# Tracking a shared scratch buffer by 1024-byte pages in place of barriers between stages

### Which function is being tuned?

```python
for l in range(2):                       # DEPTH 2, D 1024, 2048 tokens per core
    h = _rmsnorm(x, mix_norm_g[l])
    p = h @ w_in[l]
    hq, hff, hfb, hi, hg, nq, nk, nv, ca, cg = jnp.split(p, split_idx, axis=-1)
    y_hg = _hgrn2(hq, hff, hfb, hi, hg, lbs[l], hg_norm_g[l])   # 4 heads, chunkwise gated recurrence, both directions
    y_na = _neighbourhood_attention(nq, nk, nv, na_rpb[l])      # 4 heads, 8 x 16 neighbourhood on a 32 x 64 grid
    y_cv = _conformer_conv(ca, cg, conv_w[l], conv_b[l], conv_ln_g[l], conv_ln_b[l])  # GLU, depthwise 31, channel norm, swish
    mixed = jnp.concatenate([y_hg, y_na, y_cv], axis=-1)
    x = x + mixed @ w_out[l]
    h = _rmsnorm(x, ffn_norm_g[l])
    gt, up = jnp.split(h @ w_gate_up[l], 2, axis=-1)            # FFN 2816
    x = x + (jax.nn.silu(gt) * up) @ w_down[l]
return _rmsnorm(x, final_norm_g)
```

### What does the change do?

A helper `pages` turns every access pattern on BIG into the list of 1024-byte pages that its byte range touches, from its lowest to its highest byte in a partition. All helpers, and the operations recorded directly, add these pages to their reads and writes, beside the logical names, which stay. All ten barriers (one in the lower bounds, four in each of two layers, one before the final normalisation) are taken out. Some memsets also get a cost figure for the scheduler. Left out of the diff are the same edit to the other helpers (act, tt, ts, cp) and to a memset that is not part of the full program.

```diff
+        PAGE = 1024
+
+        def pages(*aps):
+            out = []
+            for ap in aps:
+                if ap is None or isinstance(ap, (int, float)):
+                    continue
+                if ap.tensor.name != "BIG":
+                    continue
+                esz = mybir.dt.size(ap.dtype)
+                dims = [list(d) for d in ap.ap]
+                pstep = int(dims[0][0])
+                lo = (int(ap.offset) % pstep) * esz
+                ext = 0
+                for st, cnt in dims[1:]:
+                    ext += (int(cnt) - 1) * abs(int(st))
+                hi = lo + (ext + 1) * esz
+                for k in range(lo // PAGE, (hi - 1) // PAGE + 1):
+                    out.append(("pg", k))
+            return out
...
         def dma(q, out, in_, slot, reads=(), writes=(), nobar=False):
             nbytes = fsz(out) * int(out.shape[0]) * 4
-            return P.op(q, lambda e: e.dma_start(out=out, in_=in_), reads, writes, dma_slot=slot, nobar=nobar,
-                        cost=nbytes / 330e3)
+            return P.op(q, lambda e: e.dma_start(out=out, in_=in_), list(reads) + pages(in_), list(writes) + pages(out),
+                        dma_slot=slot, nobar=nobar, cost=nbytes / 330e3)
 
         def mm(out, lhsT, rhs, start, stop, reads, writes, **kw):
-            return P.op("pe", lambda e: e.matmul(out, lhsT, rhs, start=start, stop=stop, **kw), reads, writes,
-                        cost=0.05 + fsz(rhs) / 1600.0)
+            return P.op("pe", lambda e: e.matmul(out, lhsT, rhs, start=start, stop=stop, **kw),
+                        list(reads) + pages(lhsT, rhs), writes, cost=0.05 + fsz(rhs) / 1600.0)
 
         def tr(out, in_, ident, reads, writes):
-            return P.op("pe", lambda e: e.transpose(out, in_, ident), reads, writes, cost=0.12)
+            return P.op("pe", lambda e: e.transpose(out, in_, ident), list(reads) + pages(in_), writes, cost=0.12)
...
         def stt(out, in0, scalar, in1, op0, op1, reads, writes):
             return P.op("dve", lambda e: e.scalar_tensor_tensor(out=out, in0=in0, scalar=scalar, in1=in1,
-                                                                 op0=op0, op1=op1), reads, writes,
+                                                                 op0=op0, op1=op1),
+                        list(reads) + pages(in0, scalar, in1), list(writes) + pages(out),
                         cost=ecost("dve", fsz(out)) + 0.06)
...
         def lower_bounds():
-            P.barrier()
...
         def conv_mixer(layer):
-            P.barrier()
...
             for c in range(CH):
-                P.op("pool", lambda e, c=c: e.memset(ub[:, c, 0:16], 0.0), (), [("u", c, -1)])
-                P.op("pool", lambda e, c=c: e.memset(ub[:, c, 16 + T:2080], 0.0), (), [("u", c, 4)])
+                P.op("pool", lambda e, c=c: e.memset(ub[:, c, 0:16], 0.0), (), [("u", c, -1)] + pages(ub[:, c, 0:16]))
+                P.op("pool", lambda e, c=c: e.memset(ub[:, c, 16 + T:2080], 0.0), (),
+                     [("u", c, 4)] + pages(ub[:, c, 16 + T:2080]))
...
         def na_mixer(layer):
-            P.barrier()
...
-            P.op("pool", lambda e: e.memset(SCR[:, 2048:6144], 0.0), (), ["Kbd"])
-            P.op("pool", lambda e: e.memset(VTbd_flat, 0.0), (), ["VTbd"])
+            P.op("pool", lambda e: e.memset(SCR[:, 2048:6144], 0.0), (), ["Kbd"] + pages(SCR[:, 2048:6144]), cost=3.5)
+            P.op("pool", lambda e: e.memset(VTbd_flat, 0.0), (), ["VTbd"] + pages(VTbd_flat), cost=3.5)
...
         def hgrn2_head(layer, h):
-            if h == 0:
-                P.barrier()
...
-                P.op("pool", lambda e, ho=ho: e.memset(ho["kkx_flat"], 0.0), (), [("kkx", ho["i"])])
+                P.op("pool", lambda e, ho=ho: e.memset(ho["kkx_flat"], 0.0), (), [("kkx", ho["i"])] + pages(ho["kkx_flat"]),
+                     cost=1.0)
...
                 P.op("dve", lambda e: e.tensor_tensor_scan(out=C_, data0=scm, data1=B_, initial=0.0,
-                                                          op0=ALU.mult, op1=ALU.add), [nB, "kf"], [nC], cost=1.25)
+                                                          op0=ALU.mult, op1=ALU.add), [nB, "kf"] + pages(B_), [nC] + pages(C_), cost=1.25)
...
         def out_proj(layer):
-            P.barrier()
...
         def final_out():
-            P.barrier()
```

More of the change, by code:

```diff
@@ L340, in act @@
             return P.op("act", lambda e: e.activation(out=out, in_=in_, func=func, scale=scale, bias=bias, **kw),
-                        reads, writes, cost=ecost("act", fsz(out)))
+                        list(reads) + pages(in_, bias if not isinstance(bias, float) else None),
+                        list(writes) + pages(out, accum_out), cost=ecost("act", fsz(out)))
         def tt(eng, out, in0, in1, op, reads, writes):
-            return P.op(eng, lambda e: e.tensor_tensor(out=out, in0=in0, in1=in1, op=op), reads, writes,
-                        cost=ecost(eng, fsz(out)))
+            return P.op(eng, lambda e: e.tensor_tensor(out=out, in0=in0, in1=in1, op=op),
+                        list(reads) + pages(in0, in1), list(writes) + pages(out), cost=ecost(eng, fsz(out)))
         def ts(eng, out, in0, s1, op0, reads, writes, s2=None, op1=None):
@@ L349, in ts @@
                 return P.op(eng, lambda e: e.tensor_scalar(out=out, in0=in0, scalar1=s1, scalar2=None, op0=op0),
-                            reads, writes, cost=ecost(eng, fsz(out)))
+                            list(reads) + pages(in0, s1), list(writes) + pages(out), cost=ecost(eng, fsz(out)))
             return P.op(eng, lambda e: e.tensor_scalar(out=out, in0=in0, scalar1=s1, scalar2=s2, op0=op0, op1=op1),
-                        reads, writes, cost=ecost(eng, fsz(out)))
+                        list(reads) + pages(in0, s1, s2), list(writes) + pages(out), cost=ecost(eng, fsz(out)))
         def stt(out, in0, scalar, in1, op0, op1, reads, writes):
             return P.op("dve", lambda e: e.scalar_tensor_tensor(out=out, in0=in0, scalar=scalar, in1=in1,
-                                                                 op0=op0, op1=op1), reads, writes,
+                                                                 op0=op0, op1=op1),
+                        list(reads) + pages(in0, scalar, in1), list(writes) + pages(out),
                         cost=ecost("dve", fsz(out)) + 0.06)
@@ L360, in cp @@
             if eng == "act":
-                return P.op("act", lambda e: e.copy(out=out, in_=in_), reads, writes, cost=ecost("act", fsz(out)))
-            return P.op(eng, lambda e: e.tensor_copy(out=out, in_=in_), reads, writes, cost=ecost(eng, fsz(out)))
+                return P.op("act", lambda e: e.copy(out=out, in_=in_), list(reads) + pages(in_),
+                            list(writes) + pages(out), cost=ecost("act", fsz(out)))
+            return P.op(eng, lambda e: e.tensor_copy(out=out, in_=in_), list(reads) + pages(in_),
+                        list(writes) + pages(out), cost=ecost(eng, fsz(out)))
         wslot_ctr = [0]
@@ L877, in build_program @@
         if stage in ("conv", "na", "hg"):
-            P.op("pool", lambda e: e.memset(BIG[:, 0:KC * T], 0.0), (), mixall)
+            P.op("pool", lambda e: e.memset(BIG[:, 0:KC * T], 0.0), (), mixall + pages(BIG[:, 0:KC * T]))
         for layer in range(nlayers):
```

### What does the profiler show before the change?

One profiled execution on the slowest core, in us unless ns is written; L12 is line 12 of the kernel. 1 busy time (PEld: TensorE's weight loads), 2 busy tenths in 40 slices (PEclk: granted clock), 3 DMA queues, 4 the chain that ended last, 5 costly groups with the idle time before them and its releaser, 6 DMA issues.

```text
span 2616.2 us, 35070 instructions; the slowest of 8 cores (2603.8 to 2616.2 us)
## 1 busy us (share of the span) xinstructions
PE 2122.1 (81%) x10956; PEld 980.8 (37%) x10956; DVE 1131.6 (43%) x2047; ACT 1049.0 (40%) x2058; POOL 175.3 (7%) x190
## 2 busy tenths in 40 slices
PE   5867876677678999999968687677676989999997
PEld 2322333333333444444323233343333434444444
DVE  4333548668655111111153344867768341111114
ACT  4233557667644110111043355767767141101103
POOL 0001000000000110010100100000000001001100
PEclk8988997887889999999979899887787999999998
DMA  8200202021014676565412002022011145646563
GB/s 183 21 0 16 21 1 20 2 21 17 1 17 47 67 79 74 65 81 77 61 24 21 16 1 21 1 21 21 1 17 17 23 54 71 89 64 81 68 86 137
DMA packets 199076, 111.67 MB, mean 43 GB/s; under 512 B 44528, under 2 KB 194160, under 8 KB 198896
## 3 DMA queue, kind: packets, MB, share of 16 engines
q0 software_dynamic: 192992, 89.14, 28.1%
q1 hardware_dynamic: 5904, 20.28, 2.3%
HBM read 190.15 MB, written 8.39 MB: 76 GB/s over the span
## 4 chain that ended last, share of the span: by engine, by line
PE 60%; DVE 14%; ACT 12%; issue 9%; DMA 4%; DVEq 0%; ACTq 0%; SPq 0%; POOL 0%; POOLq 0%
PE ps L330 58%; ACT BIG L340 9%; DVE BIG L344 5%; DVE BIG L355 4%; ACT BIG L361 3%; DVE hT L355 2%; PE ps L334 2%; DMA WB<-w_down 1%; DVE xT L344 1%; DMA BIG<-x 1%; DVE BIG L650 1%; DMA WB<-w_gate_up 1%; DVE BIG L362 1%; DVEq L224 0%; DVE BIG L351 0%
## 5 line engine op out<-in xcount | busy, mean ns | idle before, releaser
L330 PE MATMUL ps<-hT,WB 128*128 128x512 bf16 x4480 | 1164.8, 399 | 142.4 <-DVE BIG L344 75.3
L330 PEld LDWEIGHTS ps<-hT,WB 128*128 128x128 bf16 x4480 | 444.0, 101 | 705.0 <-issue 275.5
L330 PE MATMUL ps<-BIG 128*128 128x128 bf16 (+7 forms) x2440 | 467.5, 284 | 191.8 <-ACT BIG L361 55.6
L340 ACT ACTIVATE BIG<-ps 128x512 f32<-128x512 f32 x416 | 246.4, 595 | 830.6 <-PE ps L330 715.4
L340 ACT ACTIVATE BIG<-BIG 128x512 f32<-128x512 f32 (+8 forms) x932 | 492.7, 546 | 191.4 <-DVE BIG L355 57.7
L330 PE MATMUL ps<-BIG,WB 128*128 128x512 bf16 x1920 | 430.9, 382 | 23.1 <-DVE xT L344 12.8
L330 PEld LDWEIGHTS ps<-BIG 128*128 128x128 bf16 x2440 | 221.4, 106 | 443.0 <-issue 373.3
L344 DVE TENSOR_TENSOR BIG<-BIG,ps 128x512 bf16<-128x512 f32 (+1 forms) x240 | 164.5, 686 | 480.4 <-PE ps L330 479.3
L330 PEld LDWEIGHTS ps<-BIG,WB 128*128 128x128 bf16 x1920 | 185.0, 98 | 265.5 <-issue 55.7
L344 DVE TENSOR_TENSOR xT<-xT,ps 128x512 f32<-128x512 f32 x128 | 84.6, 686 | 360.8 <-PE ps L330 360.8
L344 DVE TENSOR_TENSOR BIG<-BIG 128x512 f32<-128x512 f32 (+3 forms) x298 | 195.1, 667 | 81.8 <-ACT BIG L340 64.5
(11 more groups left out here) (42 smaller groups left out, 724.2 us busy)
## 6 DMA issues: line engine op xcount, KB each, us to landing
WB<-w_gate_up POOLq DMA_DIRECT2D x88, 512.0 KB, 7.8
WB<-w_down POOLq DMA_DIRECT2D x16, 1408.0 KB, 11.7
WB<-w_in POOLq DMA_DIRECT2D x40, 256.0 KB, 5.8
BIG<-x SPq DMA_DIRECT2D x16, 512.0 KB, 6.0
out<-BIG SPq DMA_DIRECT2D x16, 512.0 KB, 2.8
WB<-w_in POOLq DMA_DIRECT2D x10, 512.0 KB, 8.9
WB<-w_out POOLq DMA_DIRECT2D x4, 1024.0 KB, 8.8
BIG<-nab SPq DMA_DIRECT2D x2, 960.0 KB, 5.2
```

Of the source, the lines that this page charges most:

```text
L330: return P.op("pe", lambda e: e.matmul(out, lhsT, rhs, start=start, stop=stop, **kw), reads, writes, cost=0.05 + fsz(rhs) / 1600.0)
L340: return P.op("act", lambda e: e.activation(out=out, in_=in_, func=func, scale=scale, bias=bias, **kw), reads, writes, cost=ecost("act", f ...
```

### How fast was the old version?

| what | value |
|---|---|
| time, median of 3 | 2621.44 us |
| profiled execution: its time, span of its slowest core | 2617.73 us, 2616.2 us |
| PE busy | 2122.1 us (81%) |
| DVE busy | 1131.6 us (43%) |
| ACT busy | 1049.0 us (40%) |
| POOL busy | 175.3 us (7%) |
| chain that ended last | PE 60%, DVE 14%, ACT 12%, issue 9%, DMA 4% |

### Faster or slower?

New time over old: 1.1617, so slower.

The changed kernel took 3043.31 us (median of ten runs) against 2621.07 us for the kernel before (ten runs beside it): a ratio of 1.1617, 95% interval 1.1603 to 1.1632, so 16% slower. The forecast was 2665 us, at most 2780.

The account below looks back on a forecast made before the run. Where the change acts, it saw the limit as latency between three engines, with TensorE starved. From 2621 us, minus 90 for barriers, plus 134 for false sharing, it expected about 2665 us, between 2560 and 2780.

Parts of the forecast that it names:

- the barriers' gain: Ten barriers removed: layers give about 85 us through earlier projections at stage edges, the end 5: minus 90 us.
- the strongest way to the other side: Recurrence slack hides false dependencies, only 25 us show, barriers' 90 us remain: 2556 us; faster by over 2% given 0.2.
- Recurrence: forecast 80 us: False sharing among recurrence tiles adds an estimated 1.3 us per unit of 12.5, 10%: 80 us over 64 units.
- The two kinds of link that it named: Recurrence: X1 shares a page with Sb0; X0 shares one with dec1 and kkx1, so every second unit waits.
- an X1 update that waits for what reads Sb0: Recurrence: X1 update waits for the cast (0.40 us) and the matmuls reading Sb0, which used to run beside it.
- About 1 us per tile pair plus some queueing gives an estimated 1.3 us per unit: Recurrence: sizing of false sharing's cost, 1.3 us per unit of 12.5, giving 80 us over 64 units.
- Attention: forecast 30 us: PT0/PT1 and, for wide tiles, TMP0/TMP1 share pages, so exponential and matmuls serialise where two tiles alternated: 30 us.
- 0.3 us for half of the units: Attention: false sharing costs 0.3 us each for half of 212 units, 30 us.
- Channel norm: forecast 24 us: In the channel norm tmp2 and sg share a page: 8 blocks of 3 us, 24 us.
- the convolution's early start: Without barriers, early convolution projections run under the normalisation, winning 10 to 15 us per layer.
- The 5 us forecast for the end: The end of the kernel gains 5 us from barrier removal, part of the minus 90 us.

### Why was the prediction wrong?

The measured kernel is 16.2% slower (3043 us), where 2665 us was forecast, 1.7% slower, with 2780 us as the upper bound. The main cause is false sharing at 1024-byte pages: with pages of 32 bytes and nothing else changed the kernel took 0.988 of the time before, and with the barriers put back and the 1024-byte pages kept it took 1.188. The forecast had false sharing outweigh the barriers, and that was right. Of the terms of its sum, the recurrence and attention were far too small, the channel norm and the barriers' gain too large, and the final norm was missing. What the forecast named as the strongest way to the other side, slack in the recurrence that hides the false waits, did not come: the recurrence lost 292 us.

**Recurrence: forecast 80 us, measured 292.** The forecast allowed 1.3 us per unit of about 12; the scans of the two layers went from 370 and 377 us to 509 and 529, which is 4.6 us per unit over 64 units. The two kinds of link that it named are there. Inside a unit, the states X0 and X1 and their bf16 copies Sb0 and Sb1 lie in shared pages, so tiles came 1.4 and 1.9 us apart with 0.8 us of updates in each; with small pages there alone they came 1.04 us apart and the kernel was 150 us faster than the changed one. The forecast saw half of this link, an X1 update that waits for what reads Sb0. That X0 and X1 share a page as well, so that an X0 update waits for the cast of X1, it did not name. Between units, the rearranged keys kkx1 and the decay column dec1 of the odd units share a page with X0, and dec0 shares one with another tile of the odd units (which the forecast did not name), so the updates stood still for 4.7 us at a hand-over; undoing this alone gave 156 us back.

The failed step is "About 1 us per tile pair plus some queueing gives an estimated 1.3 us per unit". The lengthening inside a unit was sized about right per pair of tiles (1.4 + 1.9 us instead of twice 1.04, so 1.25 us), but a unit has two such pairs, which makes 2.5 us. The hand-over, 4.7 us in every second unit, makes up to 2.35 us per unit, and had no term of its own. The forecast gives no reason why 1.3 us would do for both. No slack hid either: undoing one link alone gave back 2.3 and 2.4 us per unit. That each engine was about 70% busy did not help. Busy shares say how full an engine is, not how much a chain may grow.

**The order, not only the waits.** The forecast treated the links as waits at run time. When the true waits were emitted with the order made from 1024-byte pages, the scans still took 470 and 495 us: 215 us stayed of the 289 lost against the kernel with 32-byte pages. The list scheduler believes a false dependency and lays each engine's instructions out for it, and the engines then run that order. Ahead of the recurrence it was the reverse: with the true waits the first scan came at 349 us, against 339 with 32-byte pages and 417 in the changed kernel.

**Attention: forecast 30 us, measured about 110 in its units and 160 with what lies around them.** Between the kernel with 32-byte pages and the changed kernel, the part ahead of the first scan differs by 77.5 us and the part between the layers by 82.9. From the first exponential to the last logarithm, the units of a pair of heads took 68 to 69 us in the changed kernel and 39 to 43 with 32-byte pages; over four such stretches that is 110 us, 0.52 us for each of 212 units. The failed step is 0.3 us for half of the units. Wide units came every 2.0 us, where two tiles in alternation had come about every 1.0 to 1.25 us.

The forecast added up durations measured at the full clock. While the kernel before had the granted clock back at 1.00 soon after the units began, it stayed at 0.50 in the chain that had become serial, and a 512-column matmul of that chain is listed with 0.58 to 0.63 instead of 0.38 us. The Trainium skill, page "TensorE: Matmul & The Clock Gate", section "Part 1: The HAM clock gate", says that the array's clock is set by how busy TensorE has been recently and is halved when it is not; this trace agrees (1.00 to 0.62 and then 0.50 where TensorE waited for copies between short transposes, 0.50 on through units that wait for each other, 1.00 in the same units before). In the recurrence the clock fell as well, from 0.84 to 0.71 over the scans of layer 0. How much of either loss is the clock's and how much the waits' was not measured apart.

Another 27 us lie between the two pairs' units. In the kernel before, three casts of the second pair's values (at 255.8, 266.4 and 276.3 us) run among the first pair's units; in the changed kernel none does before 307.9. By the layout the values' tile VTbd begins in the page in which TMP1, a score tile of the first pair's units, ends, so its casts wait for those units. The forecast did not name this link, and no run tries it apart. Most of what is left of the 160 us lies ahead of the first pair's units.

**Channel norm: forecast 24 us, measured none that shows in the pace.** The blocks of the convolution start their norm every 20 to 21 us in the changed kernel (casts at 122.5, 142.3, 163.5 and 184.5 us), and just as far apart with 32-byte pages (117.8, 139.8, 160.9, 182.9). The norm itself did get about as much longer as forecast (in the second block 17.1 us from the cast to the last product, instead of 13.5), but the convolution's matmuls run beside it. The failed step is to count hidden time as lost. Only the last block's norm, 20.7 instead of 16 us, has no convolution beside it, so that up to about 5 us per layer may have shown.

**Final norm: not in the forecast.** The partial sums of four output tiles lie within 64 bytes. With 1024-byte pages the tiles went one by one, 4.3 us each, and the output stores stretched over 65.2 us instead of 28.3. Since the first store came 8 us sooner after the last scan than before, the part behind the last scan grew by 29 us.

**Barriers: forecast 90 us gained, measured about 55 ahead of the two recurrences and 7 behind the last.** With 32-byte pages the first scan came 23 us earlier, the stretch between the layers was 32 us shorter, and the first store came 7 us sooner after the last scan. In layer 0 the first convolution output came 11 us earlier, but only 3.6 us were left at the end of the last channel norm; the edge from there to attention gave 11 us, attention to recurrence 8, the output projection under the last recurrence unit 9. So the failed term is the convolution's early start. Its lead was still 10 us at the third block's norm and 6 at the fourth's, where attention's first projections already run among the convolution's work. The 5 us forecast for the end are open, because even 32-byte pages tied final tiles in pairs. With 1024-byte pages, taking the barriers out was worth 68 us.

The parts add up: 292 + 160 - 55 + 29 = 426 us, against 426.9 between the two spans. They must, since the 160 us are taken against the kernel with 32-byte pages and the 55 us are that kernel's gain in the same two parts.

### What carries over to other kernels?

Before replacing a barrier by tracking on address ranges, list which tiles share a granule, above all the small ones (a decay column, a partial sum, a state tile) and double buffers whose start is not a multiple of the granule: with this layout the removed barriers were worth about 60 us, and 1024-byte granules cost about 460 us against 32-byte ones. Take the granule as fine as the smallest tile, or align the tiles. A static scheduler that is fed false dependencies builds them into its order, so thinning the emitted waits afterwards brings back only a part (here about half of the whole loss, and a quarter of the recurrence's). A link that ends the overlap of two units is to be priced by the chain's new length, counted as often as it occurs in a unit, and at the lower of the two clocks if TensorE is in it; the engines' spare share says nothing of it.

### What did the runs show of the hardware that was not expected?

That a chain of false waits was enough to keep the granted clock down. In both kernels it falls to 0.50 in the transposes ahead of attention units. In the kernel before it is 0.86 from 248 to 252 us and 1.00 from there on. In the changed kernel it is 0.50 throughout the first pair's 66 us and 0.53 over the second pair's 67 us, with almost the same matmuls as before (154 and 158 in the trace of the second pair's units) and busy times on VectorE and ScalarE that did not move (25.5 and 25.7 us, 25.3 and 26.3 us). TensorE's busy time there was 48.1 instead of 30.1 us for the same work, so a busy row reads as load and is in part the slower clock. No run showed a cost of the additional recorded dependencies as such: the kernel with 32-byte pages everywhere was 1.2% faster than the kernel before.
